# Which partition each token of an expert is placed on, in a mixture-of-experts layer

### Which function is being tuned?

```python
def route(h, w_router, router_bias):
    scores = jax.nn.sigmoid(h @ w_router)                 # 512 tokens x 64 experts
    choice = scores + router_bias
    ...                                                   # the best 4 of 8 groups stay
    _, idx = lax.top_k(jnp.where(emask, choice, -jnp.inf), TOP_K)     # 8 experts a token
    w = jnp.take_along_axis(scores, idx, axis=1)
    return idx, w / jnp.sum(w, axis=-1, keepdims=True) * ROUTED_SCALE

def block(args):                                          # one expert, its tokens
    tok, e = args
    xb = h[tok]
    return (jax.nn.silu(xb @ w_exp_gate[e]) * (xb @ w_exp_up[e])) @ w_exp_down[e]

out = out * row_w[:, None]
return jax.ops.segment_sum(out, row_tok, num_segments=N)  # added back into the tokens' rows
```

### What was edited?

The table `slot_rank` gets another pattern. An iota with pattern `[[step, count], ...]` writes the sums of the steps, the last pair running fastest.

```diff
-            step(pool.iota(slot_rank[:, :], pattern=[[1, 16], [16, 8]], base=0, channel_multiplier=0,
+            step(pool.iota(slot_rank[:, :], pattern=[[8, 2], [64, 2], [1, 8], [16, 4]], base=0, channel_multiplier=0,
                            allow_small_or_imprecise_dtypes=True))
```

### What does the profiler show before the change?

One profiled execution on the slowest core, in us unless ns is written; L12 is line 12 of the kernel. 1 busy time (PEld: TensorE's weight loads), 2 busy tenths in 40 slices (PEclk: granted clock), 3 DMA queues, 4 the chain that ended last, 5 costly groups with the idle time before them and its releaser, 6 DMA issues.

```text
span 1277.4 us, 16583 instructions
## 1 busy us (share of the span) xinstructions
PE 1114.9 (87%) x5548; PEld 893.8 (70%) x5549; DVE 984.0 (77%) x1345; ACT 760.9 (60%) x1010; POOL 454.5 (36%) x205
## 2 busy tenths in 40 slices
PE   3689998988889989899999899889899999899980
PEld 3569876677778764588887777777777777777770
DVE  6733368877675445999998898889888889888857
ACT  3385533443452122588887777777777777777752
POOL 1243402121277001033444444444444444444310
PEclk9799988989999989999999999999999999999995
DMA  9433253544336553689999899999998999998955
GB/s 298 143 119 100 66 165 99 168 130 146 119 132 224 205 208 153 244 317 355 368 344 339 335 350 347 332 352 332 335 342 318 342 349 336 328 353 309 333 153 189
DMA packets 101946, 324.88 MB, mean 254 GB/s; under 512 B 16131, under 2 KB 58238, under 8 KB 75903
## 3 DMA queue, kind: packets, MB, share of 16 engines
q1 hardware_dynamic: 80735, 284.25, 59.0%
q0 software_dynamic: 21152, 39.88, 12.4%
HBM read 315.12 MB, written 45.63 MB: 282 GB/s over the span
## 4 chain that ended last, share of the span: by engine, by line
PE 48%; DMA 30%; DVE 13%; issue 4%; ACT 3%; SPq 2%; DVEq 0%; ACTq 0%
DMA wring<-in_w_exp_down_dram 26%; PE psum L1546 13%; PE psum L1548 13%; PE psum L1547 13%; PE psum L1810 2%; PE psum L1855 2%; DMA wring<-in_w_exp_up_dram 2%; DVE m_hi L1397 1%; SPq L444 1%; DVE sums_onehot L1003 1%; DMA wring<-in_w_ada_dram 1%; DVE wring L1117 1%; DVE ring_r L1405 1%; DMA wring<-in_w_in_dram 1%; PE psum L1639 1%
## 5 line engine op out<-in xcount | busy, mean ns | idle before, releaser
L650 POOL DMA_INDIRECT ffn_sum<-gate_b,idx_i x67 | 155.6, 2322 | 382.5 <-ACT gate_b L895 359.9
L1547 PE MATMUL psum<-ring_r,m_hi 128*128 128x512 f32 x536 | 211.4, 394 | 0.0
L600 POOL TENSOR_TENSOR w_lo<-wring,w_hi 128x2048 fp32r<-128x2048 f32 x25 | 115.9, 4640 | 267.0 <-ACT w_hi L704 267.0
L640 POOL DMA_INDIRECT G<-xn_scratch,idx_i x67 | 158.7, 2369 | 79.5 <-DVE idx_i L1380 53.0
L1405 DVE TENSOR_TENSOR ring_r<-wring,h_hi 128x2048 fp32r<-128x2048 f32 x68 | 154.5, 2287 | 22.1 <-ACT h_hi L849 21.2
L1405 DVE TENSOR_TENSOR ring_r<-wring,h_lo 128x2048 fp32r<-128x2048 f32 x66 | 150.2, 2288 | 18.3 <-ACT h_lo L849 17.4
L849 ACT ACTIVATE h_hi<-wring 128x2048 fp32r<-128x2048 f32 x68 | 129.7, 1923 | 47.3 <-DMA wring<-in_w_exp_up_dram 38.6
L849 ACT ACTIVATE h_lo<-wring 128x2048 fp32r<-128x2048 f32 x66 | 126.3, 1924 | 44.6 <-DMA wring<-in_w_exp_up_dram 38.4
L1546 PE MATMUL psum<-h_hi,w_hi 128*128 128x512 f32 x296 | 125.4, 424 | 24.6 <-DVE mod L1017 8.2
L1546 PE MATMUL psum<-h_hi,m_hi 128*128 128x512 f32 x272 | 110.0, 404 | 18.6 <-DVE m_hi L1397 18.6
L1546 PE MATMUL psum<-h_lo,m_hi 128*128 128x512 f32 x264 | 107.4, 407 | 19.7 <-DVE m_hi L1397 19.7
(11 more groups left out here) (282 smaller groups left out, 2470.2 us busy)
## 6 DMA issues: line engine op xcount, KB each, us to landing
wring<-in_w_exp_gate_dram SPq DMA_DIRECT2D x67, 1024.0 KB, 26.7
wring<-in_w_exp_up_dram SPq DMA_DIRECT2D x67, 1024.0 KB, 30.1
wring<-in_w_exp_down_dram SPq DMA_DIRECT2D x67, 1024.0 KB, 29.7
wring<-in_w_ada_dram SPq DMA_DIRECT2D x24, 1024.0 KB, 5.9
wring<-in_w_in_dram SPq DMA_DIRECT2D x9, 1024.0 KB, 5.4
wring<-in_w_gate_dram SPq DMA_DIRECT2D x8, 1024.0 KB, 5.3
x_sb<-in_x_dram SPq DMA_DIRECT2D x8, 512.0 KB, 9.1
wring<-in_w_out_dram SPq DMA_DIRECT2D x4, 1024.0 KB, 9.3
```

Of the source, the lines that this page charges most:

```text
L600: pool.tensor_tensor(split[q][:, :], slot(q), split[hi][:, :].bitcast(F32), ALU.subtract).then_inc(w_lo_ready, 1)
L640: pool.indirect_dma_start(out=x_exp[:, j % DEPTH, :], out_offset=None, in_=xn2_d[:, :], in_offset=bass.IndirectOffsetOnAxis(ap=idx_i[:, j: ...
L650: pool.indirect_dma_start(out=sum_d[j % 2][:, :], out_offset=bass.IndirectOffsetOnAxis(ap=idx_i[:, j:j + 1], axis=0), in_=y_bufs[j % 2], i ...
L1547: pe.matmul(out, lhs[0], rhs[1], start=False, stop=False)
```

### What were the times without the change?

| | |
|---|---|
| median of three runs | 1285.05 us (1280.8 to 1286.9) |
| the profiled execution's own time | 1279.16 us |
| its span, first to last instruction | 1277.4 us |
| mean granted TensorE clock | 0.956 |
| busy over the span | PE 87%, DVE 77%, PEld 70%, ACT 60%, POOL 36% |
| moved by the DMA engines | 324.88 MB, mean 254 GB/s |

### Did it help?

Run time went down by 5.4%.

The changed kernel takes 1214.81 us in the median of four runs (1213.35 to 1216.54), against 1285.97 us for the kernel before beside it. The ratio is 0.9455, 95% interval 0.9424 to 0.9485: 5.5% faster, where 1215 us was forecast. That the two agree to 0.2 us is in part luck: the four runs lie over 3 us, those of the kernel before over 6. The profiled execution has a span of 1214.3 us.

A forecast was written before the change was run, and what follows sets the result against it. Most of the loop was taken as bound by eight overfull DMA engines, 10.94 us an expert against PE's 9.55. Savings of 64.3 + 5.5 = 69.8 us took 1279.16 to 1209.4, as a median 1215; range 1203 to 1238.

The forecast's parts named there:

- PE's own pace is the floor, 9.55 us: Expert loop: PE sets the period after the change, 9.55 us an expert, as in the first 13 experts before.
- The engines are uneven, by the partition's bits: Loop transfers: engine is 8 b6 + (b4 b3 b2) of the partition; fullest engine gets 7.17 tokens before, 4.35 after.
- 0.481 us a token, fitted: Loop: a token's gather and add together on the fullest engine, (10.94 - 7.49) / 7.17 = 0.481 us.
- 7.49 for the weights alone: Loop: each engine's 24 weight packets of 8 KB an expert, at 0.312 us each, take 7.49 us.
- The loop, 64.3 us: First 59 loop periods: 563.4 us at 9.55 each instead of 627.7, 64.3 us less.
- The loop's end, 5.5 us: Experts 59 to 64: five periods take 47.8 us instead of 53.2, 5.5 us less.
- The overflow block's load: Loop's end: its w_exp_up, 23.62 us long on the chain before, lands before ACT asks; no gain there if it stays late.
- The reserve of 14 us: Loop: slack of 14 us before transfers slower than PE set the period; after the change 2 us of it used.
- Nothing elsewhere: Iota, one_hot, tokens, indices, the last two blocks, final sums and norms: 0 us change.
- the sum's 69.8: Whole kernel: 64.3 us from the first 59 periods plus 5.5 from the next five, 69.8 us less.
- A gate load lands in 10 to 20 us, and not growing: Loop, a sign of being right: w_exp_gate loads land in 10 to 20 us instead of 27.4, without growing.
- Shared limit: Rival, loop: memory holds the sixteen engines to 386 GB/s or less, period 10.0 to 10.5 us, 1250 us; chance 0.11.

The follow-up runs named there:

- three more tables: Changed kernel with only the table replaced: ranks filling engine by engine 1311.99 us, rank equal to partition 1299.57, ranks 0 to 31 on eight engines first 1226.13.
- the six tables: Before 1285.97 us, changed 1214.81, places exchanged within engines 1214.49, ranks filling engine by engine 1311.99, rank equal to partition 1299.57, eight engines first 1226.13.
- half then half: Changed kernel with a table putting ranks 0 to 31 on eight engines and 32 to 63 on the other eight: 1226.13 us, ratio to before 0.9544.
- one after the other: Changed kernel with a table whose ranks fill one engine's eight slots, then the next engine's: 1311.99 us, ratio to before 1.0234.
- the extra loads: Changed kernel plus an unread 256 KB load a period from expert 4 on: 1244.49 us with one buffer, 1234.46 with two in turn.
- the plain order: Changed kernel with a table of rank equal to partition: 1299.57 us, ratio to before 1.0131.
- The run with two extra buffers: Changed kernel plus 256 KB a period into two buffers in turn, SP waiting for the load of two experts ago: 1234.46 us, ratio to before 0.9612.

### Why was the prediction right?

- *PE's own pace is the floor, 9.55 us.* Right: 9.54 in 59 periods, PE without a gap, and 9.54 again with no rows moved at all.
- *The engines are uneven, by the partition's bits.* Right. It stood on one period; three more tables lie on the same line. Expected and measured: 11.34 and 11.38, 11.21 and 11.28, 9.94 and 9.97. The sixteen steps of one semaphore show the eight and eight, and no other choice of four partition bits puts the six tables in their order.
- *0.481 us a token, fitted.* Right within 0.01: from 5.09 to 8.0 tokens the period grows by 11.38 - 9.97 us, 0.485 a token, and that line meets 0 tokens at 7.50 us, where the prediction had 7.49 for the weights alone. It splits into 0.157 and 0.324.
- *The loop, 64.3 us.* 64.8. *The loop's end, 5.5 us.* 5.8. The overflow block's load is off the chain, which in 1117.9 to 1165.3 is PE alone.
- *The reserve of 14 us.* Right in size. What the other tables need over PE's pace, summed up to the period in which they lose it, gives 31 x 0.39 = 12 us for half then half, 9 x 1.79 = 16 for one after the other, and 26 x 0.65 = 17 with the extra loads, which the forecasts of those two runs had coming some five periods too early. Half then half was 4 us over the middle of its forecast.
- *Nothing elsewhere.* Right in the medians, 71.2 us against the sum's 69.8. In the profiled pair the first half was 5.4 us later and the last part 2.2 us longer; the first is the spread of that half between executions, the second was not traced to a cause.
- *A gate load lands in 10 to 20 us, and not growing.* Missed in both parts, with no effect on the time. The median is 9.0, and the landing grows, from 7.2 us at the loop's start to 10.0 around 1000 us. That it should not grow did not fit the prediction's own sum, which had the fullest engine at 9.58 us against PE's 9.55, 2 us in all. By the line through the other tables it needs 7.50 + 4.35 x 0.485 = 9.61 us for experts 13 to 58, 0.07 over PE's 9.54; that is 3 us in 46 periods, about what the landing grew. With no rows moved it does not grow: 4.8 us at both ends.
- *Shared limit.* Fell: 383 GB/s in the loop, and 393 with the extra load. The Trainium skill, SBUF — State Buffer, section "Summary: rules for kernel authors", would have 358 GB/s between HBM and SBUF; here the measurement decides, with one core of the chip at work. The Trainium skill, DMA: Bandwidth & Descriptors, section "The descriptor swizzle", states the mapping by these bits for a 1 MiB transfer to 128 partitions. By these runs it holds for the rows of indirect transfers, adding ones too.

### What carries over to other kernels?

A mean share of 0.93 over sixteen DMA engines, with loads that land later and later, can be eight full engines and eight that wait. Work out which engine each partition's rows run on and count the rows of the fullest one; when an indirect transfer fills only part of its slots, deal the used slots over the engines. Here one constant table was worth 5.5%, and the plain order would have been 1.3% slower than the start.

When you add a load to measure room, don't let it wait for itself: the landing of one load was as long as a period, and the wait became the bound. With a wait two experts deep it was still on the chain.

### What did the runs show of the hardware that was not expected?

- A share of 1.02 over 439 us, with nobody waiting and loads landing in 9 to 12.6 us. The share sums the packets' own times, and 17 or more large packets are open at once for a sixth of the time, so a share of 1.0 is no bound by itself. The run with two extra buffers shows the same 1.02 with gate loads landing in 23.5 us and a period of 10.17 us. What tells the cases apart is the landing time.
- POOL's issue of an add took 2652 ns in the median when the loop was bound by transfers and 1599 ns at PE's pace, with the same 128 numbers. The half-then-half table, in between, shows 1929. The gather's issue showed no such thing. Nobody waited for it, and its cause was not looked for.
